# A two-layer diffusion trunk: mask signals split in two, and the output gate's projection placed beside the latents' first inverses

### Which function is being tuned?

```python
def _dn_project(h, w_in, conv_w, a_log, dt_bias):
    z = h @ w_in
    qkv = jax.nn.silu(_dwconv(z[..., :DN_QKV], conv_w))
    ...
    zg = z[..., DN_QKV:DN_QKV + DN_V]
    ...

def _gated_delta_chunked(q, k, v, g, beta, s0):
    ...
    L = jnp.where(strict, jnp.einsum('bhnid,bhnjd->bhnij', kb, k) * decay, 0.0)
    rhs = jnp.concatenate([v * beta[..., None], kb * jnp.exp(gc)[..., None]], axis=-1)
    sol = lax.linalg.triangular_solve(jnp.eye(C, dtype=jnp.float32) + L, rhs,
                                      left_side=True, lower=True, unit_diagonal=True)
    ...

def _dn_out(o, zg, o_norm, w_out):
    B, H, S, dv = o.shape
    y = _rms(o.transpose(0, 2, 1, 3), o_norm) * jax.nn.silu(zg.reshape(B, S, H, dv).astype(jnp.float32))
    return y.reshape(B, S, H * dv).astype(zg.dtype) @ w_out
```

### What was edited?

`dve_masks` is split. The mask of `X` is made and signalled as soon as `X` is subtracted, ahead of the subtraction of `XT`; the mask of `XT` has a signal of its own, which TensorE takes only ahead of the products that read `XTo`. This holds for contexts and latents. The gate's projection leaves `pe_odd_project` and `act_odd_project` and becomes a third part beside the first two inverses: from its eighth step on, one group in two of every three steps. Its four weight chunks go through one place of their own (1 MB, where the scans' `ox.ob` lies later), so each is loaded after the last group of the one before it. The transposed input `ox.hT` moves to the contexts' residual rows, so that it outlives the lanes' buffers.

```diff
--- before.py
+++ after.py
@@ -213,6 +213,7 @@
         f_ld = [sem(f"front_weights_landed{i}") for i in range(8)]
         g_ld = [sem(f"side_weights_landed{i}") for i in range(2)]
         h_ld = [sem(f"dn_weights_landed{i}") for i in range(4)]
+        z_ld = sem("gate_weights_landed")
         q_ld = [sem(f"last_queries_landed{i}") for i in range(6)]
         bcs_ld = [sem("context_vectors_landed"), sem("latent_vectors_landed")]
         g2_ld = sem("context_gate_landed")
@@ -341,7 +342,8 @@
         run = lambda a, n: [a + i for i in range(n)]
         F = Feed(front_slots, f_ld, ada(0, 0, 8) + [W_EVIN + i for i in (6, 7, 0, 1, 2, 3, 4, 5)] + ada(0, 8, 20) + run(W_EVOUT, 4) + run(W_WQ[0], 8))
         GF = Feed(side_slots, g_ld, ada(0, 20, 24) + [W_EVIN + i for i in (6, 7, 0, 1, 2, 3, 4, 5)] + run(W_EVOUT, 4) + run(W_WQ[0], 8) + ada(1, 0, 24) + run(W_DNIN + 4, 8))
-        H = Feed(dn_slots, h_ld, run(W_DNIN, 16) + run(W_DNOUT, 4))
+        H = Feed(dn_slots, h_ld, run(W_DNIN, 12) + run(W_DNOUT, 4))
+        Z = Feed([big[:, AT_HT:AT_HT + 2 * D].rearrange("p (k c) -> p k c", k=KD)], [z_ld], run(W_DNIN + 12, 4))
         AT_LAST = AT_CDN + PART_W["dn"]
         last_slots = [big[:, AT_LAST + i * 2048:AT_LAST + (i + 1) * 2048].rearrange("p (k c) -> p k c", k=KD) for i in range(6)]
         Q = Feed(last_slots, q_ld, run(W_WQ[1], 8))
@@ -352,7 +354,7 @@
 
             if l == 0:
                 return F.used[32 + 4 * which + i]
-            return H.used[16 + i] if which else (xn_ready.sem, xn_ready.made)
+            return H.used[12 + i] if which else (xn_ready.sem, xn_ready.made)
 
         def tile_list(l):
             return range(NT)
@@ -1434,7 +1436,7 @@
         ox.k, ox.v, ox.q, ox.zg = (two(big[:, i * 2048:(i + 1) * 2048]) for i in range(4))
         ox.of = ox.q
         ox.ob = two(big[:, AT_HT:AT_HT + 2048])
-        ox.hT = big[:, AT_HT + 2048:AT_HT + 4096].rearrange("p (k t) -> p k t", k=KD)
+        ox.hT = rctx.rearrange("p (k t) -> p k t", k=KD)
         ox.xn = ox.k
         gates_of(ox, big[:, AT_HT + 6144:AT_HT + 6144 + 1024])
         AT_CONV = AT_HT + 7168
@@ -1456,7 +1458,8 @@
         norm_ready = Signal(sem("qk_normed"))
         dgc_ready = Signal(sem("dn_decay_operand_ready"))
         lc_ready = Signal(sem("dn_triangle_ready"))
-        level_ready, block_ready = Signal(sem("dn_level_ready")), Signal(sem("dn_level_block_ready"))
+        level_ready, turned_ready = Signal(sem("dn_level_ready")), Signal(sem("dn_level_turned_ready"))
+        block_ready = Signal(sem("dn_level_block_ready"))
         rhs_ready, inv_ready = Signal(sem("dn_rhs_ready")), Signal(sem("dn_inverse_ready"))
         dec_in, dec_exp = Signal(sem("decay_in")), Signal(sem("decay_exp"))
         vn_ready, s_ready = Signal(sem("vnew_ready")), Signal(sem("state_ready"))
@@ -1592,17 +1595,6 @@
                     mark["cturn", s, q - 3] = pa.closed
                 yield PROJ_W
             mark["projected", s] = pa.closed
-            if s:
-                for c in range(4):
-                    j, w = feed.get(nc.tensor, W_DNIN + 12 + c)
-                    for r in range(2):
-                        b = pa.open(nc.tensor)
-                        for kk in range(KD):
-                            last = nc.tensor.matmul(b[:, 0:WCH], o.hT[:, kk, r * P:(r + 1) * P], w[:, kk, :],
-                                                    start=(kk == 0), stop=(kk == KD - 1))
-                        pa.close(last)
-                    feed.used[j] = (pa.full, pa.closed)
-                mark["projected", s] = pa.closed
             norm_ready.take(nc.tensor)
 
         def act_odd_project(s):
@@ -1649,13 +1641,6 @@
                                                     b[:, 0:XW].rearrange("p (t c) -> p t c", t=2), ACT.Copy))
                     mark["carried", s, q - 3] = pa.left
                 yield PROJ_W
-            if s:
-                for c in range(4):
-                    for r in range(2):
-                        b = pa.take(nc.scalar)
-                        pa.release(nc.scalar.activation(ox.zg[:, r, c * WCH:(c + 1) * WCH], b[:, 0:WCH], ACT.Silu))
-                mark["zg"] = pa.left
-
         def dve_odd_project(dv, s):
             o = O[s]
             blocks = blocks_of(s)
@@ -1810,6 +1795,7 @@
                 job = pa.opened
                 yield INV_W
                 nc.tensor.wait_ge(pa.free, job)
+                turned_ready.take(nc.tensor)
                 if li < LAST:
                     b = dq.open(nc.tensor)
                     for v in range(4):
@@ -1891,9 +1877,10 @@
 
         def dve_masks(b_, s, li):
 
-            mask = over_units(lvl[:, li, 1])
-            nc.vector.tensor_tensor(b_.Xc, b_.X, mask, ALU.mult)
-            level_ready.give(nc.vector.tensor_tensor(b_.XTo, b_.XT, mask, ALU.mult))
+            level_ready.give(nc.vector.tensor_tensor(b_.Xc, b_.X, over_units(lvl[:, li, 1]), ALU.mult))
+
+        def dve_masks_turned(b_, li):
+            turned_ready.give(nc.vector.tensor_tensor(b_.XTo, b_.XT, over_units(lvl[:, li, 1]), ALU.mult))
 
         def scale_rows(eng, out_, src, r, cols, by, gp):
             rows = over_dirs(src[:, r, cols].rearrange("p (h c) -> p h c", h=2))
@@ -1951,6 +1938,7 @@
             dv(nc.vector.tensor_tensor(b_.XT, b_.LT, over_units(lvl[:, 0, 0]), ALU.mult))
             dv(nc.vector.tensor_tensor(b_.XT, identu, b_.XT, ALU.subtract))
             dve_masks(b_, s, 1)
+            dve_masks_turned(b_, 1)
             yield INV_W
             for li in range(1, LAST + 1):
                 yield INV_W
@@ -1969,11 +1957,14 @@
                 if li < LAST:
                     b = dq.take(nc.vector)
                     dq.release(nc.vector.tensor_tensor(b_.X, b_.X, quad(b[:, :]), ALU.subtract))
+                    nc.vector.wait_ge(dq.free, dq.left)
+                    nc.vector.wait_ge(pa.full, mark["reach", s, gp, li])
+                    dve_masks(b_, s, li + 1)
                 b = dq.take(nc.vector)
                 dq.release(nc.vector.tensor_tensor(b_.XT, b_.XT, quad(b[:, :]), ALU.subtract))
                 nc.vector.wait_ge(dq.free, dq.left)
                 if li < LAST:
-                    dve_masks(b_, s, li + 1)
+                    dve_masks_turned(b_, li + 1)
                 yield INV_W
             for r in range(2):
                 ins = nc.vector.tensor_tensor(u4(b_.XTu[:, r]), over_dirs(b_.XT[:, 2 * r:2 * r + 2, :]), over_heads(incl[:, 1:3]), ALU.mult)
@@ -2120,14 +2111,43 @@
                 if ws:
                     yield max(ws)
 
-        def groups_ctx(inv, scan):
+
+        Z_AT = 7
+
+        def pe_gate():
+            for _ in range(Z_AT):
+                yield INV_W
+            for c in range(4):
+                j, w = Z.get(nc.tensor, W_DNIN + 12 + c)
+                for r in range(2):
+                    b = pa.open(nc.tensor)
+                    for kk in range(KD):
+                        last = nc.tensor.matmul(b[:, 0:WCH], ox.hT[:, kk, r * P:(r + 1) * P], w[:, kk, :],
+                                                start=(kk == 0), stop=(kk == KD - 1))
+                    pa.close(last)
+                    Z.used[j] = (pa.full, pa.closed)
+                    yield INV_W
+                yield INV_W
+
+        def act_gate():
+            for _ in range(Z_AT):
+                yield INV_W
+            for c in range(4):
+                for r in range(2):
+                    b = pa.take(nc.scalar)
+                    pa.release(nc.scalar.activation(ox.zg[:, r, c * WCH:(c + 1) * WCH], b[:, 0:WCH], ACT.Silu))
+                    yield INV_W
+                yield INV_W
+            mark["zg"] = pa.left
+
+        def groups_ctx(inv, scan, gate=None):
             yield from inv(0, 0, 0)
             for gp in range(1, NG):
                 yield from side_by_side(inv(0, 0, gp), scan(0, 0, gp - 1))
             yield from scan(0, 0, NG - 1)
 
-        def groups_x(inv, scan):
-            yield from side_by_side(inv(1, 0, 0), inv(1, 1, 1))
+        def groups_x(inv, scan, gate=lambda: iter(())):
+            yield from side_by_side(inv(1, 0, 0), inv(1, 1, 1), gate())
             yield from side_by_side(inv(1, 0, 2), scan(1, 0, 0), inv(1, 1, 3), scan(1, 1, 1))
             yield from side_by_side(scan(1, 0, 2), scan(1, 1, 3))
 
@@ -2135,7 +2155,7 @@
         def pe_odd(s, feed):
             yield from pe_odd_norm(s)
             yield from pe_odd_project(s, feed)
-            yield from (groups_x if s else groups_ctx)(pe_inv, pe_scan)
+            yield from (groups_x if s else groups_ctx)(pe_inv, pe_scan, pe_gate)
             if s == 0:
                 oc.sc[0].drain(nc.tensor)
                 oc.dq[0].drain(nc.tensor)
@@ -2145,7 +2165,7 @@
             yield from act_odd_project(s)
             if s == 0:
                 rows_stored(nc.scalar, 47)
-            yield from (groups_x if s else groups_ctx)(act_inv, act_scan)
```

(5 more changed lines are left out.)

### What does the profiler show before the change?

One profiled execution on the slowest core, in us unless ns is written; L12 is line 12 of the kernel. 1 busy time (PEld: TensorE's weight loads), 2 busy tenths in 40 slices (PEclk: granted clock), 3 DMA queues, 4 the chain that ended last, 5 costly groups with the idle time before them and its releaser, 6 DMA issues.

```text
span 3094.5 us, 29357 instructions
## 1 busy us (share of the span) xinstructions
PE 2578.2 (83%) x9452; PEld 1461.3 (47%) x9452; DVE 2033.7 (66%) x4779; ACT 720.3 (23%) x1706; POOL 1779.3 (57%) x1631
## 2 busy tenths in 40 slices
PE   7888798798789889899889897976677877777777
PEld 4557463244455433366455554756565622222222
DVE  1335668887675665578999983555854866666654
ACT  2221213233121111233222222321221222222121
POOL 1012577777777676677766673003210777777776
PEclk9999999999999999999999998987887999999999
DMA  7344899999999999999999896300003899999998
GB/s 312 123 138 175 320 411 394 347 360 353 393 410 412 410 411 412 411 401 386 341 325 319 311 330 247 132 28 1 1 33 145 321 388 408 404 406 406 409 403 357
DMA packets 244983, 951.05 MB, mean 307 GB/s; under 512 B 28576, under 2 KB 29024, under 8 KB 228832
## 3 DMA queue, kind: packets, MB, share of 16 engines
q0 software_dynamic: 223472, 809.16, 68.1%
q1 hardware_dynamic: 21360, 140.01, 11.6%
HBM read 947.91 MB, written 1.15 MB: 307 GB/s over the span
## 4 chain that ended last, share of the span: by engine, by line
PE 38%; DMA 21%; POOL 16%; DVE 15%; issue 9%; ACT 2%; SPq 0%; DVEq 0%; POOLq 0%; ACTq 0%
DMA big<-in_peer_v_dram,big 19%; POOL big L1117 16%; PE bank L1351 14%; PE bank L1568 4%; PE bank L390 4%; PE bank L517 3%; PE bank L972 2%; DVE big L1273 2%; PE bank L904 1%; DMA big<-in_peer_u_dram,big 1%; PE bank L2195 1%; DVE big L1896 1%; PE bank L1807 1%; DVE big L1895 1%; PE bank L1820 1%
## 5 line engine op out<-in xcount | busy, mean ns | idle before, releaser
L1351 PE MATMUL bank<-big 128*128 128x512 f32 x2864 | 1391.6, 618 | 261.2 <-DMA big<-in_peer_v_dram,big 253.7
L1273 DVE SCALAR_TENSOR_TENSOR big<-big 128x1024 f32<-128x1024 f32 x768 | 936.1, 1222 | 506.7 <-DMA big<-in_peer_u_dram,big 498.9
L1117 POOL DMA_INDIRECT big<-in_peer_u_dram,big x768 | 837.6, 1091 | 482.7 <-issue 224.1
L1117 POOL DMA_INDIRECT big<-in_peer_v_dram,big x768 | 855.4, 1114 | 304.4 <-issue 167.9
L1351 PEld LDWEIGHTS bank<-big 128*128 128x128 f32 x2864 | 511.8, 193 | 984.9 <-DMA big<-in_peer_v_dram,big 539.2
L1320 ACT ACTIVATE big<-fix,big 128x128 f32<-128x128 f32 x716 | 253.0, 394 | 630.9 <-PE bank L1351 423.6
L390 PE MATMUL bank<-big,cs 128*2 128x256 f32 x768 | 182.7, 394 | 25.3 <-DVE big L413 11.2
L1994 POOL TENSOR_TENSOR big<-big 128x512 f32<-128x512 f32 x20 | 31.4, 1570 | 294.6 <-ACT big L1852 248.0
L972 PE MATMUL bank<-big 128*128 128x256 f32 x768 | 176.3, 388 | 6.8 <-ACT big L983 5.1
L972 PEld LDWEIGHTS bank<-big 128*128 128x128 f32 x768 | 149.6, 196 | 37.1 <-issue 11.5
L1568 PE MATMUL bank<-big 128*128 128x256 f32 x640 | 148.6, 387 | 5.8 <-ACT big L1643 5.8
(11 more groups left out here) (340 smaller groups left out, 2828.2 us busy)
## 6 DMA issues: line engine op xcount, KB each, us to landing
big<-in_wstream_dram SPq DMA_DIRECT2D x124, 1024.0 KB, 7.9
big<-in_peer_u_dram,big POOLq DMA_INDIRECT x768, 7.5
big<-in_peer_v_dram,big POOLq DMA_INDIRECT x768, 7.5
big<-mods_scratch POOLq DMA_DIRECT2D x7, 512.0 KB, 5.2
big<-mods_scratch SPq DMA_DIRECT2D x5, 512.0 KB, 15.8
big<-in_c_dn_dram SPq DMA_DIRECT2D x1, 1216.0 KB, 11.8
R<-in_ctx_in_dram SPq DMA_DIRECT2D x1, 1024.0 KB, 9.9
R<-in_x_dram SPq DMA_DIRECT2D x1, 1024.0 KB, 7.9
```

Source lines behind the costliest of these rows:

```text
L1117: nc.gpsimd.indirect_dma_start(ring[:, m % RING, :], None, tab(l, which), bass.IndirectOffsetOnAxis(idx[:, g % 4, k:k + 1], 0)).then_inc(l ...
L1273: nc.vector.scalar_tensor_tensor(out=uring[:, m % RING, :], in0=uring[:, m % RING, :], scalar=1.0, in1=hts[t // 2 if l == 0 else 0][:, t % ...
L1351: last = nc.tensor.matmul(yb[half][:, :], diag[:, m % DIAG, :], vring[:, m % RING, half * 512:(half + 1) * 512], start=(row == 0), stop=(r ...
```

### How long did it take before?

| | |
|---|---|
| median of 3 runs | 3094.48 us (3093.02 to 3102.95) |
| the profiled execution's own time, its span | 3096.44 us, 3094.5 us |
| PE / DVE / POOL / ACT busy | 83% / 66% / 57% / 23% |
| mean granted TensorE clock | 0.95 |
| stretch 2033 to 2062 us: PE, DVE busy of 29.0 us | 29.00, 3.94 us; clock 0.94 |
| stretch 2104 to 2155 us: PE, DVE busy of 51.0 us | 35.81, 27.45 us; clock 0.79 |
| stretch 2212 to 2270 us: PE, DVE busy of 58.0 us | 43.46, 45.30 us; clock 0.87 |
| DMA share in those three stretches | 0.00 |

### What was predicted before the run?

It took the round between TensorE, ScalarE and VectorE in the latents' part of layer 1 as the bound; -25.6 (earlier start) + 14.5 (gate groups) - 6.5 (masks) gave about -18, so 3077 us, range 3067 to 3090.

### Did it help?

New time over old: 0.9956, so close to no change.

The kernel with the change takes 3081.48 us (median of 7, 3077.19 to 3091.82); the kernel before, run beside it, 3098.02 us (median of 7). The ratio is 0.9956, with a 95% interval of 0.9941 to 0.9970: 13.6 us shorter (9 to 18); the two medians lie 16.5 us apart, which is inside that interval. The profiled execution took 3078.24 us, its span is 3076.4 us against 3094.5.

What follows compares the result with a forecast made beforehand.

Steps and rivals of the forecast that it cites:

- The inverses start 25.6 us earlier: Latents' part of layer 1: with the gate's projection behind them, the inverses start about 25.6 us earlier.
- The gate's groups give back 14.5 us in the levels of the first pair: Latents' first two inverses: rounds of 14 us for three levels, +11, and the first late group +3.5; together about +14.5.
- The masks are worth 2.5 us in the one level of the first pair that is free of gate work: Latents' first pair: signalled after the first mask, the second lane's reach product starts earlier, -2.5 us in that level.
- The masks are worth 5 us in the second pair: Latents' second pair of inverses: earlier mask signal counts only in part, as scans fill the gaps; -5 us.
- One more table load of ScalarE costs 1 us: Latents' inverses: one more ScalarE table load takes 1 us off the masks' gain.
- Gate and masks as two separate gains: Latents' part of layer 1: the sum set the gate's move at -25.6 + 14.5 and the masks at -6.5 us.

Runs made afterwards that it cites:

- the thin gate groups: The full change with the gate's weights loaded once and each gate group one matmul instead of eight, against the kernel before: ratio 0.9889, 3062.83 us.

### Why was the prediction right on the time and partly wrong on its parts?

The prediction was 3077 us, 18 us less; measured was a ratio of 0.9956, 13.6 us less (9 to 18). The main cause of the measured outcome is the earlier signal of the first mask. The two mask signals alone took 0.9959 of the time before (0.9937 to 0.9980), no different within the intervals from the whole change (0.9941 to 0.9970); the gate's projection moved alone took 0.9984 (0.9965 to 1.0003), which is not clear of no gain at all. In the whole change the move is a trade that nearly cancels. The intervals of the projection alone and of the whole change just touch, so how much the masks add beside the moved projection is known less well than what they give alone. The latents' DeltaNet from its norm to the end of its scans, the stage, is 17.1 us shorter in the profiled execution: its first level comes 26.8 us earlier, the levels of the first pair of inverses are 14.4 us longer, as seven of the gate's eight groups stand in them, and the second pair and the last scans are 4.7 us shorter.

- **The inverses start 25.6 us earlier, as VectorE no longer waits for the gate's projection.** Right. The time from the latents' norm to the first level's second reach product fell from 200.99 to 174.19 us, and to 176.03 us with the projection moved alone, 25.0 us less. The idle time of VectorE ahead of its memset, 25.71 us, was the right row to read: VectorE waited there for a mark that only the projection held back.
- **The gate's groups give back 14.5 us in the levels of the first pair.** Right in mechanism and size: 14.2 us with the projection moved alone, 14.4 us with the whole change. A round, from one level to the next, of 14 us was forecast; 13.8 us was measured, made up of two groups of 3.5 to 3.7, both reach products of 1.8, and 4.7 for the landing of the next weights. With the weights loaded once the round was 12.3 us without a gap on TensorE, and with one matmul in place of eight in each group 7.2 us. So of the 6.6 us between that and 13.8, about 1.5 are the single place for the weights and 5.1 the groups themselves. One thing the forecast didn't price helped: the lanes' own products ran faster beside the gate, as the granted clock was 1.00 in these rounds and 0.83 before.
- **The masks are worth 2.5 us in the one level of the first pair that is free of gate work.** Wrong. That level isn't free: the gate's eighth group stands at its start. And its second lane's reach product doesn't wait for a mask but for GpSimd, which, once the first lane's reach product is done, scales two right-hand sides (2.80 us) ahead of the second lane's block (1.26 us). TensorE waited 4.39 us there before and 4.20 us after. From the end of the eighth group to that reach product it took 9.43 us with the projection moved alone and 8.67 us with the split added, so the masks were worth 0.8 us there. The first pair's levels as a whole took 65.28 us with the split and 65.10 without. What the split gave up to their end, 1.7 us, came ahead of the first level, which was 1.8 us earlier with it; the forecast had no term for that. The rows of a middle level, on which the forecast rested, don't show the last one.
- **The masks are worth 5 us in the second pair.** Near in sum, wrong in place: the second pair took 1.9 us less than before, and the last scans, where there are no masks, 2.8 us less. With the masks joined again in the second pair alone, the second pair was 2.1 and the scans 2.9 us longer than with the whole change. Of the five profiled kernels that split the masks there, four have scans of 45.83 us at a granted clock of 0.96 and one (with the thin gate groups) 46.95 us at 0.93; the three that don't have 48.5 to 48.8 us at 0.89 or 0.90. The scans' code is the same in all. That the split shifts the clock in the work behind it fits these eight profiles; what in it does so was not isolated.
- **One more table load of ScalarE costs 1 us.** Not isolated. The stage has two more loads, 1.28 us each. One stands in the second pair, which took 114.21 us against 113.81 with the mask signals alone, where that load is absent; this speaks for less than 1 us there.
- **Gate and masks as two separate gains.** This is what the forecast left unsaid, and where a reader of it would go wrong. It took the masks for the small part because it priced them beside the gate, and it priced only the wait. Alone they shorten three rounds from 10.3 to 7.6 or 8.0 us, and the first pair's levels from 50.89 to 40.62 us. In a round of 10.27 us before, TensorE was busy for 7.52 us at a granted clock of 0.83; in a round of 7.57 us with the mask signals alone, it was busy for 5.62 us at 1.00 with the same work. So 1.9 of the 2.7 us are busy time at the higher clock and 0.8 are waits. With the gate's projection moved alone the clock in these rounds is 1.00 too, and TensorE waits there only for weights: the moved groups and the earlier signal draw on the same waits and the same clock. With the split in place, moving the projection brings the start 25.9 us forward and costs 65.28 - 40.62 = 24.7 us in the levels. The stage is 399.51 us with both and 400.31 us with the masks alone: the move adds nothing that these runs can measure.
- **18 us forecast, 13.6 measured.** The stage of the profiled executions is 17.1 us shorter, close to the forecast sum. The rest of the program scatters by more than the difference to 13.6: in the eight profiled kernels the stage begins between 1898.4 and 1910.7 us, in no order with the changes.

In the kernel before, VectorE's turned mask took 1.75 us in the second lane and 0.68 us in the first. The timeline of that kernel has a GpSimd product of the same length beside the slow one, and none beside the fast one:

```profile
2112.29 1.75 POOL L1994 TENSOR_TENSOR big<-big 128x512 f32<-128x512 f32 x1 [3.81 <-PE bank L1807]
...
2120.58 0.68 DVE L1896 TENSOR_TENSOR big<-big 128x512 f32<-128x512 f32 x1
```

This fits what the Trainium skill, page "SBUF — State Buffer", section "SBUF: two separate sides", says: the port pair that VectorE and GpSimd share is locked by one of them for a whole instruction while the other blocks. The trace agrees in that both engines' operations are longer where they overlap, each reading two operands from SBUF: GpSimd's takes 1.27 us with VectorE idle. It doesn't show who held the lock.

### What carries over to other kernels?

Before work is moved into an engine's idle time, remove the cheap part of that idle time first and look at what is left: here a second signal between two masks, with a ratio of 0.9959 alone, used the same gaps as the moved projection, and each hid the other's worth. Read the granted clock of such a round beside its waits: here two thirds of what the signal gave were in the busy time. Price a round with and without the moved work in every level, the last too, as another engine can set that one. Where a single buffer is refilled between two uses, compare the landing with the work in between: 4.7 us of landing cost 1.2 to 1.5 us a round here, as 3.6 us of other products ran under it.

### What did the hardware show beyond that?

Pieces of work with the same order of instructions differed by 5%, together with TensorE's granted clock. The second pair of inverses took 122.42 us with TensorE busy for 87.64 us at a clock of 0.80 with the gate's projection moved alone, and 116.29 us with 81.76 us busy at 0.85 where the masks were split in the contexts and the first pair besides. The last scans took 48.62 us before and 45.83 us after; the windows of the kernel before and of the kernel after:

```profile
2271.04:2319.66 48.62, 39.44 (x352) 33.07 (x352) 24.69 (x74) 16.59 (x33) 2.18 (x4) 0.89 0.13 45
```

```profile
2255.10:2300.93 45.83, 36.53 (x352) 30.66 (x352) 24.67 (x74) 16.59 (x33) 2.19 (x4) 0.96 0.15 48
```

The count of TensorE's instructions and VectorE's busy time agree; TensorE's busy time is 2.9 us less. The timeline before has the same eight records of a state product at 1.16 and at 2.08 us within the scans:

```profile
2289.05 1.16 PE L2043 MATMUL bank<-big 128*128 128x128 f32 x8
...
2297.34 2.08 PE L2043 MATMUL bank<-big 128*128 128x128 f32 x8
```

which is nearly the ratio of the clock's two levels, 2.4 and 1.2 GHz; after, all of them took 1.16 us. The slow ones came after scans with short waits of 0.9 to 1.1 us, as did the fast ones, so these rows don't tell what lowered the clock there. The Trainium skill, page "TensorE: Matmul & The Clock Gate", section "What's actually happening", says of a kernel's start that how many matmuls run at the low clock is "run-variable". Here the last scans repeat to 0.3 us within two groups of kernels, four at 45.83 us and three at 48.5 to 48.8, with one kernel between them at 46.95, which speaks against mere chance; the second pair, 6.1 us apart in two kernels, is one profile each and decides nothing.
